# Masks of all attention chunks applied as minima on VectorE, new PSUM banks by kind, and an order of TensorE that prefers units of the same array shape

**Profile.** One profiled execution on the slowest core, in us unless ns is written; L12 is line 12 of the kernel. 1 busy time (PEld: TensorE's weight loads), 2 busy tenths in 40 slices (PEclk: granted clock), 3 DMA queues, 4 the chain that ended last, 5 costly groups with the idle time before them and its releaser, 6 DMA issues.

```text
span 1212.5 us, 19732 instructions; the slowest of 8 cores (1197.6 to 1212.5 us)
## 1 busy us (share of the span) xinstructions
PE 1128.2 (93%) x6037; PEld 481.3 (40%) x6037; DVE 622.4 (51%) x1166; ACT 551.9 (46%) x984; POOL 321.2 (26%) x798
## 2 busy tenths in 40 slices
PE   4998978899988999898999889999999999999996
PEld 2443433233332333333444344444444444444442
DVE  1467757664796612566656786842421432233233
ACT  1467768776899666766210433640131023103200
POOL 6367556540354200000006764510000000000000
PEclk9999989999999899999999999999999999999998
DMA  9627699574488162401648666781252144224011
GB/s 136 103 54 88 88 136 136 112 124 102 89 140 140 69 227 87 88 1 27 182 161 259 219 237 238 256 304 48 75 204 104 70 139 141 104 70 149 26 35 52
DMA packets 33349, 152.10 MB, mean 125 GB/s; under 512 B 4960, under 2 KB 5216, under 8 KB 26976
## 3 DMA queue, kind: packets, MB, share of 16 engines
q1 hardware_dynamic: 26352, 115.57, 28.1%
q0 software_dynamic: 6896, 35.28, 21.2%
HBM read 152.55 MB, written 54.53 MB: 171 GB/s over the span
## 4 chain that ended last, share of the span: by engine, by line
PE 82%; DMA 5%; issue 4%; ACT 4%; DVE 3%; POOL 2%; DVEq 0%; ACTq 0%; POOLq 0%; SPq 0%
PE psum L821 40%; PE psum L987 18%; PE psum L924 5%; PE psum L961 5%; PE psum L883 4%; PE psum L910 4%; PE psum L901 3%; PE psum L872 2%; ACT ptile L1061 1%; DMA w_gs<-w_g 1%; DMA xT<-x_t 1%; DMA sgr<-g_scr 1%; ACT rtmp L1030 1%; DMA g_scr<-sgs 1%; DMA w_cv<-w_cv 1%
## 5 line engine op out<-in xcount | busy, mean ns | idle before, releaser
L821 PE MATMUL psum<-mT,wup 128*128 128x512 bf16 x1024 | 224.8, 380 | 3.1 <-ACT mT L1105 2.3
L987 PE MATMUL psum<-w_dn,upT 128*128 128x512 bf16 x1024 | 221.7, 379 | 0.0
L1061 ACT ACTIVATE ptile<-psum 128x512 bf16<-128x512 f32 (+3 forms) x320 | 145.9, 538 | 48.5 <-PE psum L910 25.4
L821 PEld LDWEIGHTS psum<-mT,wup 128*128 128x128 bf16 x1024 | 100.0, 98 | 123.0 <-issue 5.2
L987 PEld LDWEIGHTS psum<-w_dn,upT 128*128 128x128 bf16 x1024 | 100.2, 98 | 120.8
L1114 ACT ACTIVATE rt<-psum 128x512 bf16<-128x512 f32 x128 | 75.7, 596 | 155.4 <-PE psum L821 153.0
L1275 DVE TENSOR_SCALAR_CACHE_REDUCE junk<-score,tk 128x512 bf16<-128x512 f32 (+6 forms) x70 | 107.9, 1541 | 47.4 <-POOL tk L1465 23.9
L821 PE MATMUL psum<-xT,w_gs 128*128 128x512 bf16 x512 | 122.6, 383 | 7.9 <-DMA w_gs<-w_g 5.8
L1424 POOL TENSOR_SCALAR mv<-mv 128x1 f32<-128x1 f32 (+1 forms) x36 | 12.2, 339 | 416.8 <-DVE mv L1141 412.1
L1396 DVE TENSOR_TENSOR upT<-rt 128x512 bf16<-128x512 bf16 x128 | 56.6, 449 | 125.4 <-ACT rt L1114 123.6
L1126 ACT ACTIVATE nn<-xr,mv 128x1024 f32<-128x1024 f32 x16 | 19.8, 1240 | 182.9 <-DVE mv L1145 182.9
(11 more groups left out here) (116 smaller groups left out, 1400.2 us busy)
## 6 DMA issues: line engine op xcount, KB each, us to landing
wup<-w_up_b SPq DMA_DIRECT2D x32, 1024.0 KB, 5.0
g_scr<-sgs SPq DMA_DIRECT2D x32, 512.0 KB, 4.9
sgr<-g_scr SPq DMA_DIRECT2D x32, 512.0 KB, 5.2
w_up_b<-w_up POOLq DMA_DIRECT2D x16, 512.0 KB, 10.0
w_dn_b<-w_down POOLq DMA_DIRECT2D x16, 512.0 KB, 8.4
w_dn<-w_dn_b SPq DMA_DIRECT2D x8, 1024.0 KB, 9.3
xr<-x SPq DMA_DIRECT2D x16, 512.0 KB, 4.9
h_scr<-nn SPq DMA_DIRECT2D x16, 512.0 KB, 3.7
```

The lines of the kernel that those rows point to most:

```text
L821: i = nc.tensor.matmul(p, w(c), x[:, c, :], start=(c == 0), stop=(c == n - 1))
L987: i = nc.tensor.matmul(b.f32, k.upT[f][:, t * 128:(t + 1) * 128], k.w_dn[f // 4][:, f % 4, half * 512:(half + 1) * 512], start=(f == 0), s ...
L1061: nc.scalar.activation(out=k.ptile[:, a % 4, g, 0:n], in_=ps.of(u + (g,)).f32[:, 0:n], func=AF.Exp, scale=0.125).then_inc(*done.on(("exp", ...
```

**Timings so far.**

- median of 3 runs: 1206.31 us (1206.06 to 1293.07)
- the profiled execution, its own time: 1213.52 us
- its span, slowest core: 1212.5 us
- spans of the eight cores: 1197.6 to 1212.5 us
- granted TensorE clock, mean by core: 0.986 to 0.994 of full
- TensorE busy: 1128.2 us, 93%
- VectorE busy: 622.4 us, 51%
- ScalarE busy: 551.9 us, 46%
- GpSimd busy: 321.2 us, 26%
- share of TensorE in the chain that ended last: 82%

**Reference program.**

```python
BATCH, SEQ, D_MODEL = 8, 2048, 1024      # 8 query heads, 2 KV heads, head size 64
def one_block(args):                     # 128 queries
    qb, qib, wib, blk = args
    logits = jnp.einsum("bqhd,bsd->bqhs", qib, ki)               # 8 indexer heads of 64
    score = jnp.einsum("bqh,bqhs->bqs", wib, jax.nn.relu(logits)) * idx_scale
    score = jnp.where(causal[None], score, -jnp.inf)
    _, sel = lax.top_k(score, 256)                               # keys kept by each query
    ...
    att = jnp.einsum("bqgrd,bqkgd->bqgrk", qg, kg) * attn_scale
    att = jnp.where(valid[:, :, None, None, :], att, -jnp.inf)
    p = jax.nn.softmax(att, axis=-1)
    o = jnp.einsum("bqgrk,bqkgd->bqgrd", p, vg)
```

**Patch.** The matmuls with the identity and the mask are gone for all chunks; `mask` writes 0 or 3e38 for every tile, and VectorE applies it by a minimum in every `sc` unit, after the exponential. `pv` waits for that minimum. Each kind of PSUM group gets its own list of banks: scores 0 to 3, indexer logits 0 to 4, attention accumulators 4, 6 and 7, indexer sums 5, all others any bank. When the scheduler chooses the next unit of TensorE, a unit of the array shape of the one before (64 rows: `sc`, `ixa`; 64 columns: `pv`; whole: all others) is put 20 places ahead, a switch of shape costs 0.1 us in its model, and its prices for `ixa`, `sc` and `pv` are lower. The ring length and a group size of `pv` become constants, with the values 4 and 1, which leave the ring and the groups as they were. Waits for the mask buffer to be free go from the score matmuls to the minima.

```diff
 TOPK = 256
 NIT = 10
 NEG = -1.0e30
-MASKNEG = -30000.0
 KEEP = 3.0e38
 PAIRS = 7
 RELUS = 8
@@ -113,7 +112,8 @@
         return self.groups[group]
 
 
-CLIPPED = (3,)
+RING = 4
+GROUP = 1
 
 
 def ix_cols(i, kc):
...
@@ -198,6 +198,12 @@
 def before(table, n, back):
 
     return table[n - back] if n >= back else (n - back,)
+
+
+def pv_before(m, hp, j):
+
+    x = before(AT, AT_AT[m, hp, j], RING)
+    return ("pv",) + (x[:2] + (x[2] // GROUP * GROUP,) if len(x) > 1 else x)
 
 
 def proj_units(m):
...
-        part("pe", 1.5 * mm(n), [("any", ("kit", kc)), ("any", ("qi", hh, m)), ("pe", ("ixb",) + before(IX, IX_AT[i, kc, 2 * hh + 1], RELUS))], take=[("ixl", i, kc, 2 * hh), ("ixl", i, kc, 2 * hh + 1)])
+        part("pe", mm(n) + 0.02, [("any", ("kit", kc)), ("any", ("qi", hh, m)), ("pe", ("ixb",) + before(IX, IX_AT[i, kc, 2 * hh + 1], RELUS))], take=[("ixl", i, kc, 2 * hh), ("ixl", i, kc, 2 * hh + 1)])
     elif kind == "rl":
         _, i, kc, h = u
...
         _, i, j0 = u
         m, nb = i // 4, min(8, i + 1 - j0)
-        free = all_on("pe", at_all("sc", [m - 2])) if m > 1 else []
+        free = all_on("dve", at_all("sc", [m - 2])) if m > 1 else []
         part("pe", nb * 0.06, [("dve", ("mask", i))] + free, take=[u])
         part("any", evict_us(128 * nb, 2), [("pe", u)] + free, frees=[u])
     elif kind == "sc":
         _, m, hp, j = u
         n = at_cols(m, j)
-        after = [("any", ("q", hp, m)), ("any", ("k", j // 4)), ("dve", ("const",)), ("pe", ("pv",) + before(AT, AT_AT[m, hp, j], 4))]
+        after = [("any", ("q", hp, m)), ("any", ("k", j // 4)), ("pe", pv_before(m, hp, j))]
         masked = [("any", ("mk", i, j0)) for i in range(max(2, 4 * m), 4 * m + 4) for j0 in range(0, i + 1, 8)]
-        if m in CLIPPED:
-            part("dve", 0.2 + n / 960, [("act", u)] + masked)
-        else:
-            after += masked
-        part("pe", (1.5 if m in CLIPPED else 3.5) * mm(n), after, take=[u + (0,), u + (1,)])
-        part("act", 2 * act_us(n), [("pe", u), ("pe", ("pv",) + before(AT, AT_AT[m, hp, j], 4))], frees=[u + (0,), u + (1,)])
+        part("dve", 0.2 + n / 960, [("act", u), ("dve", ("const",))] + masked)
+        part("pe", mm(n) + 0.02, after, take=[u + (0,), u + (1,)])
+        part("act", 2 * act_us(n), [("pe", u), ("pe", pv_before(m, hp, j))], frees=[u + (0,), u + (1,)])
     elif kind == "pv":
         _, m, hp, j = u
-        after = [("dve" if m in CLIPPED else "act", ("sc", m, hp, j)), ("any", ("v", j // 4))]
+        after = [("dve", ("sc", m, hp, x)) for x in range(j, j + GROUP)] + [("any", ("v", x // 4)) for x in range(j, j + GROUP)]
         if j > 0:
-            after.append(("pe", ("pv", m, hp, j - 1)))
-        part("pe", 2.2 * mm(at_cols(m, j)), after, take=[("acc", m, hp, 0), ("acc", m, hp, 1)] if j == 0 else [])
+            after.append(("pe", ("pv", m, hp, j - GROUP)))
+        part("pe", sum(2 * mm(at_cols(m, x)) + 0.02 for x in range(j, j + GROUP)), after, take=[("acc", m, hp, 0), ("acc", m, hp, 1)] if j == 0 else [])
     elif kind == "dn":
         _, m, hp = u
         n = 4 * m + hp
-        part("dve", 1.8, [("pe", ("pv", m, hp, 4 * m + 3)), ("dve", ("ym", (n - 1) // 4, (n - 1) % 4))])
+        part("dve", 1.8, [("pe", ("pv", m, hp, 4 * m + 4 - GROUP)), ("dve", ("ym", (n - 1) // 4, (n - 1) % 4))])
     elif kind == "ym":
         part("dve", 0.75, [("dve", ("dn",) + u[1:])], frees=[("acc",) + u[1:] + (g,) for g in range(2)])
     elif kind == "cw":
...
@@ -540,20 +543,15 @@
 
 
 DMA_RATE = 0.18
+SAME_SHAPE = 20
+BANKS = {"sc": (0, 1, 2, 3), "ixl": (0, 1, 2, 3, 4), "acc": (4, 6, 7), "sacc": (5,)}
 URGENT = ("bis", "mask", "mk", "range", "ixe", "dn", "ym", "dw")
 EARLY = ("const", "xl", "x", "ki", "kn", "kit", "qi", "q", "k", "v", "ixa", "ixb", "sc", "pv", "cc", "cu", "cb", "mk")
 
 
-def banks_for(group):
-
-    kind = group[0]
-    if kind == "acc":
-        return (6, 7, 0, 1, 2, 3, 4)
-    if kind == "sacc":
-        return (5,)
-    if kind in ("wo", "hT", "up", "down") or kind == "pp":
-        return tuple(range(8))
-    return (0, 1, 2, 3, 4, 6, 7)
+def shape_of(unit):
+
+    return {"sc": "rows", "ixa": "rows", "pv": "columns"}.get(unit[0], "whole")
 
 
 class Plan:
@@ -585,6 +583,7 @@
         bank_free = [0.0] * 8
         channel = 0.0
         now = 0.0
+        shape = "whole"
         while any(open_.values()):
             soonest, began = float("inf"), False
             for e in self.order:
@@ -599,12 +598,13 @@
                     if ready[key] > now:
                         soonest = min(soonest, ready[key])
                         continue
-                    if best is not None and rank[key] >= rank[best]:
+                    place = rank[key] - (SAME_SHAPE if e == "pe" and shape_of(key[1]) == shape else 0)
+                    if best is not None and place >= best_place:
                         continue
                     chosen = self.choose(parts[key].take, bank_free, now)
                     if chosen is None:
                         continue
-                    best, banks = key, chosen
+                    best, best_place, banks = key, place, chosen
                 if best is None:
                     continue
                 began = True
@@ -617,6 +617,9 @@
                 for g, b in zip(x.take, banks):
                     self.bank[g] = b
                     bank_free[b] = float("inf")
+                if e == "pe" and shape_of(x.unit) != shape:
+                    us += 0.1
+                    shape = shape_of(x.unit)
                 end = now + us
                 lag = x.lag
                 if x.mb:
...
         for g in groups:
-            usable = [b for b in banks_for(g) if bank_free[b] <= now and b not in taken]
+            usable = [b for b in BANKS.get(g[0], range(8)) if bank_free[b] <= now and b not in taken]
             if not usable:
                 return None
...
@@ -733,9 +736,9 @@
     k.junk = [at((146 + 4 * e) * KB, "junk%d" % e, [S], BF16) for e in range(2)]
     k.rtmp = [at((154 + i) * KB, "rtmp%d" % i, [512], BF16) for i in range(8)]
     k.dw = [at((162 + 2 * i) * KB, "dw%d" % i, [8, 128], BF16) for i in range(2)]
-    k.ptile = at(166 * KB, "ptile", [4, 2, 512], BF16)
-    k.dturn = at(174 * KB, "dturn", [512], F32)
-    k.rcb = at(176 * KB, "rcb", [512], F32)
+    k.ptile = at(166 * KB, "ptile", [RING, 2, 512], BF16)
+    k.dturn = at(182 * KB, "dturn", [512], F32)
+    k.rcb = at(184 * KB, "rcb", [512], F32)
     k.w_qi = [at((186 + 2 * j) * KB, "w_qi%d" % j, [NCH, 128], BF16) for j in range(4)]
     k.w_q = [at((194 + 2 * j) * KB, "w_q%d" % j, [NCH, 128], BF16) for j in range(4)]
...
@@ -899,32 +902,23 @@
             pe.wait_ge(*by(("k", j // 4)).at(("k", j // 4)))
             for g in range(2):
                 nc.tensor.matmul(banks[g].f32[:, 0:n], k.kT[64 * g:64 * g + 64, j * 128:(j + 1) * 128], k.qT[m][64 * g:64 * g + 64, hp, c0:512],
-                                 start=True, stop=m in CLIPPED).then_inc(*done.on(u + (g,)))
-            if m not in CLIPPED:
-                for i_ in range(max(2, 4 * m), 4 * m + 4):
-                    for j0 in range(0, i_ + 1, 8):
-                        pe.wait_ge(*by(("mk", i_, j0)).at(("mk", i_, j0)))
-                if m == 0:
-                    pe.wait_ge(*dve.at(("mask0",)))
-                for g in range(2):
-                    nc.tensor.matmul(banks[g].f32[:, 0:n], k.ident, k.maskT[m % 2][:, j, c0:512], start=False, stop=True).then_inc(*done.on(u + (g,)))
+                                 start=True, stop=True).then_inc(*done.on(u + (g,)))
             done.name(u)
         elif kind == "pv":
-            _, m, hp, j = u
-            n = at_cols(m, j)
-            if j == 0:
-                for g in range(2):
-                    bank(("acc", m, hp, g))
-            pe.wait_ge(*by(("v", j // 4)).at(("v", j // 4)))
+            _, m, hp, j0 = u
+            if j0 == 0:
+                for s in range(2):
+                    bank(("acc", m, hp, s))
             pe.wait_ge(*dve.at(("ones",)))
-            pt = k.ptile[:, AT_AT[m, hp, j] % 4, :, 0:n]
-            for s in range(2):
-                for g in range(2):
-                    pe.wait_ge(*(dve.at(("sc", m, hp, j)) if m in CLIPPED else act.at(("exp", m, hp, j, g))))
-                    i = nc.tensor.matmul(ps.of(("acc", m, hp, s)).f32[64 * g:64 * g + 64, 512 - n:512], k.ones if s else k.V[:, j, 64 * g:64 * g + 64], pt[:, g, :],
-                                         start=(j == 0), stop=(j == 4 * m + 3))
-                i.then_inc(*done.on(u + (s,)))
-            done.name(u)
+            for j in range(j0, j0 + GROUP):
+                n = at_cols(m, j)
+                pe.wait_ge(*by(("v", j // 4)).at(("v", j // 4)))
+                pe.wait_ge(*dve.at(("sc", m, hp, j)))
+                for s in range(2):
+                    for g in range(2):
```

(41 more changed lines are left out.)

**Estimate beforehand.** TensorE was taken to bound the first 550 us, where indexer, halvings and attention run. From 1206 us, 42 for mask matmuls and 5 for switches came off and 17 for waits and banks came on: 1176 us, range 1155 to 1203.

**Effect.** New time over old: 0.9875, so faster.

The changed kernel took 1191.95 us (median of 4 runs, 1189.73 to 1193.08) against 1207.15 us of the kernel before in the same comparison: a ratio of 0.9875, 95% interval 0.9854 to 0.9896. That is 15 us less, about half of the 30 us that were forecast, and inside the forecast range of 1155 to 1203 us. Some executions of most of these kernels took 1216 to 1377 us, with a lower granted clock on the cores of one die or both; they are left out of every ratio.

The account below looks back on a forecast made before the run.

Parts of the forecast that it names:

- 42 us of mask matmuls off TensorE: Chunks 0 to 2, 96 units: 0.53 us for each of 60 full-width units, 32 us, and 10 us for 36 narrow ones.
- 5 us fewer switches of array shape: On TensorE: fewer switches of shape may give some 5 us more, not priced better from the rows.
- 17 us of new waits for the minima and narrower bank lists: Added time: 15 us of new waits from minima on VectorE, and 2 us for narrower lists of banks.
- all of it is on the path, as TensorE is: 42 us.: First 550 us: TensorE bounds the kernel, so all 42 us of removed mask matmuls come off the time.
- The cost of the minima: 96 minima between exponential and `pv`, in VectorE's queue with halvings: order on the path, 15 us of new waits.
- The new order: TensorE's units ordered by array shape: some 5 us gained through fewer switches of shape.
- The narrower bank lists: PSUM groups limited to their own lists of banks: a cost of 2 us.

**Why the prediction was right in direction and wrong in size.**

The forecast was 1176 us, 30 us less than before; measured were 15 us less (ratio 0.9875). Its sum was: 42 us of mask matmuls off TensorE, 5 us fewer switches of array shape, 17 us of new waits for the minima and narrower bank lists.

**The step that failed: "all of it is on the path, as TensorE is: 42 us."** With all mask matmuls taken out of the kernel before, in its own order and with nothing in their place, the time fell by 10 us only, where 60 units at 0.53 us and 36 narrower ones had been 42 us of TensorE's stream (ratio 0.9914, 0.9891 to 0.9938). That is the main cause of the missing gain. The page showed TensorE busy at eight or nine tenths in nearly every slice, and the forecast took that for a bound. From 309 to 417 us, while the last threshold halvings run, TensorE didn't set the pace: with the mask matmuls out, the twenty halvings of ScalarE there all start 6.4 us earlier, none closer to the one ahead of it than before. In the clearest part ScalarE has no gap: one halving of 1.90 us and four exponentials of 2.04 us came every 4.03 us with the mask matmuls and every 4.02 us without them, and TensorE's wait for the exponential went from 1.13 to 2.11 us. There, work taken from an engine that waits in every period became waiting. Ahead of 309 us some 6 us of the removed work was gained on that core, about a quarter; what held the rest back there is open. Of the 96 masked units 74, with 31 us of the stream, stand ahead of the last transposed mask; taking the mask matmuls out of these alone gave 5.8 us, a fifth, and out of the last 22, with 10 us, gave 6.2 us, six tenths.

**The longer waits also cost clock.** Averaged over the cores, (1 - granted clock) times the span was 12 us before, 32 us after, and 32 us with the mask matmuls merely taken out. In that last kernel the waits of 2.11 us are followed by a spell of 14 us in which pairs of matmuls start 0.43 us apart instead of 0.24; before, it lasted 7 us. TensorE's busy time fell by 27 us where 42 us of stream had gone, and idle time rose by 17 us. It matters where the work goes: with only the first 74 units' mask matmuls out the mean clock was 0.977 against 0.991, with only the last 22 units' out it stayed at 0.990 in two of three executions. The Trainium skill, "TensorE: Matmul & The Clock Gate", section "What's actually happening", says that the array's clock is gated by how busy TensorE has lately been, 1.2 GHz idle and 2.4 GHz busy; these traces agree, with 0.43 us against 0.24 us behind the waits. That the spells stem from the waits is read from their order in time, from where the removed work stood, and from added matmuls that lower both (the clock column by 8 us, idle by 11 us); nothing here held the clock up with the waits left as they were, so it isn't shown.

**The cost of the minima was forecast about right in kind, at some six tenths of its size.** The forecast had 15 us. With the minima of chunks 0 to 2 out of the changed kernel the ratio was 0.9802 instead of 0.9875, 9 us (4 to 13 by the intervals, and 3 us in the mean over the cores). With the masks as minima and nothing else changed, the time was that of before (1.0003): the 10 us of the matmuls were paid back by the minima and the schedule that comes with them. The forecast had them wait in VectorE's queue among the halvings. They do stand there: the last halving ended at 432 us instead of 417. But in the changed kernel it ended at 444 us or later, and that kernel is faster, so by which wait the minima cost time isn't shown.

**The new order was the term that carried the result, and its only gain in the forecast was 5 us for fewer switches of array shape.** Without the preference for the same shape (and the 0.1 us for a switch in the model), masks, banks and prices in the model left the time where it was before (0.9994); with it, 0.9875: 1.2%, 14 us. A switch costs 0.07 to 0.1 us in the trace (0.31 us from a `pv` pair to the score matmuls, 0.22 to 0.24 us between `pv` pairs). The Trainium skill, "TensorEngine Tiling (Array Packing)", section "Key Properties", says that changing the tiling mode drains TensorE; the longer step across a switch agrees with that. The order of before had 564 switches, 88 of them due to the mask matmuls, and the forecast counted none; the 0.53 us that it took for a mask unit has one such switch in it already. The preference lowered the count from 502 to 450, which is 4 to 5 of the 14 us. By the mean of the cores busy time fell by 9.6 us, which is those switches and up to 4 us less in the clock column, and idle time by 3 us; the rest is the slowest core coming closer to the others. So by this count fewer switches are the smaller part of the gain.

**The narrower bank lists** were forecast to cost 2 us and cost nothing: without the preference the slowest core stayed where it was (0.9994 against 1.0003) while the mean of the cores fell by 8 us, of which the prices in the model may have a part, and with the preference they gained some 6 us (0.9923 with the old lists, 0.9875 with the new).

So the sum as measured, in the order in which the parts were added, is 10 us for the matmuls, given back by some 11 us for minima and their schedule, and some 15 us for order, banks and prices: 15 us in all. That half of the forecast gain came is luck: with the measured 10 and 11 us and the forecast's own 5 us for switches and 2 us for banks the sum would be 2 us less than before, and two wrong terms made up for each other in part. The parts also depend on the order: put back as zeros into the changed kernel, the same stream cost 24 us and not 10.

**What to carry to other kernels.**

A busy share of 90% does not make an engine the bound: look at one period of the stage, and if each has a wait for the same other engine, the work taken out there will turn into a longer wait, and perhaps into a slower clock behind it. Ask for the engine whose queue shows no gap in that period, and price removed work by where it stands. Where matmuls of different array shapes alternate, count the switches, at 0.07 to 0.1 us each here, but take the count for a hint only: ordering units by shape was worth 14 us here, of which the switches explain 4 to 5. And where the metric is the slowest of several cores, look at the mean too: a change of 8 us was hidden by it.

**What the runs showed of the hardware.**

The same 192 matmuls (42 us of stream) were worth 10 us when taken from one order and 24 us when added to another, with the granted clock moving from about 0.990 to 0.974 in the first case and from 0.973 to 0.980 in the second: extra matmuls in the gaps pay back part of their own cost. A minimum of 128x1024 bf16 took 0.685 us when chunk 3 was alone in having it. After, it took 0.684 us on average between 100 and 400 us and 0.748 us between 480 and 620 us; nothing here shows why.
